# Diff scores in two row groups and six banks, with the transposes of the probabilities moved

## What was changed

The eight diff score tiles of a head are issued as one block, in pairs of one tile of n = 1 and the same tile of n = 2, which use rows 0 to 31 and 32 to 63. They lie in banks 0 to 5; tiles t = 0 and t = 2 of one n share a bank. The transposed probabilities of both attentions use banks 0 to 3. The transposes of p0 come behind the whole second gate tile, and the products with the values in the middle of the third. ScalarE makes all exponentials before it copies the transposes of p0, and VectorE evacuates the latent output (pv1) after the second scans.

```diff
+DIFF_ORDER = ((1, 3), (2, 3), (1, 0), (2, 0), (1, 2), (2, 2), (1, 1), (2, 1))
+LOW = dict(B=0, s0=1, s12=2, a1=3, a2=4)
...
+def score_at(n, t):
+    if n == 0:
+        return t, 0, t
+    return {3: n - 1, 0: n + 1, 2: n + 1, 1: 3 + n}[t], P if t == 2 else 0, 4 + DIFF_ORDER.index((n, t))
...
 # TensorE, turn_p
-                    b = claim_head(pe, f"a{a}t{t}", h)
+                    claim(pe, t, "heads", low(f"a{a}", t, h))
...
 # TensorE, a head
-                scores(dqT[0:32, :], dkT[0:32, :], 1)
+                for n, t in DIFF_ORDER:
+                    b, _, _ = score_at(n, t)
+                    lane = slice(32 * (n - 1), 32 * n)
+                    if t != 2:
+                        claim(pe, b, "heads", score_use(n, t, h)[1])
+                    mm = score(dqT[lane, :], dkT[lane, :], n, t)
+                    if t:
+                        mm.then_inc(full[b], 1)
+                gate_tile(1)
                 turn_p(h, 1, p0, "exp_ready")
-                gate_tile(1, 0, 4)
+                gate_tile(2, 0, 4)
                 weigh_values(h, 1, lambda kb: v_h[:, kb, :])
-                scores(dqT[32:64, :], dkT[32:64, :], 2)
-                gate_tile(1, 4, KD)
-                gate_tile(2)
+                gate_tile(2, 4, KD)
                 turn_p(h, 2, p1, "mix_ready")
...
 # ScalarE, a head
                 take_gate(0)
+                for n, t in DIFF_ORDER:
+                    exp(n, t, (p1, p2)[n - 1])
                 for t in range(TT):
                     take_p(1, t)
-                exps(1, p1)
-                exps(2, p2)
                 take_gate(1)
                 take_gate(2)
...
 # VectorE, a head
                 scans(0)
-                maxima(1, p1, SCALE_B)
-                (reciprocal, product out of pv1 into oa_tok)
-                maxima(2, p2, SCALE_B)
+                for n, t in DIFF_ORDER:
+                    maximum(n, t, (p1, p2)[n - 1], SCALE_B)
                 (mixture of p1 and p2)
                 scans(1)
+                (reciprocal, product out of pv1 into oa_tok)
```

More of the change, by code:

```diff
@@ L137 @@
 )
-HEAD_BANK = dict(q=4, kv=5, d01=6, oa=4, C=7, qT=5, d23=4, kT=6, gate0=7, dq=4, dk=5, a1t0=4, a1t1=5, a1t2=6, a1t3=7,
-                 gate1=4, pv1=5, gate2=6, a2t0=4, a2t1=5, a2t2=7, a2t3=6, pv2=7)
+HEAD_BANK = dict(q=4, kv=5, d01=6, oa=4, C=7, qT=5, d23=4, kT=6, gate0=7, dq=4, dk=5, s1t1=4, s2t1=5, gate1=6, gate2=4,
+                 pv1=5, pv2=7)
 HEAD_FIRST, HEAD_PROJ = ("q", "kv"), ("d01", "oa", "C", "qT", "d23", "kT")
-HEAD_REST = ("gate0", "dq", "dk", "a1t0", "a1t1", "a1t2", "a1t3", "gate1", "pv1", "gate2", "a2t0", "a2t1", "a2t2", "a2t3")
-HEAD_USE, HEAD_COUNT = {}, {b: 4 * HEADS for b in range(4)} | {b: 0 for b in range(4, 8)}
+HEAD_REST = ("gate0", "dq", "dk", "s1t1", "s2t1", "gate1", "gate2", "pv1")
+LOW = dict(B=0, s0=1, s12=2, a1=3, a2=4)
+HEAD_USE, HEAD_COUNT = {}, {b: len(LOW) * HEADS for b in range(4)} | {b: 0 for b in range(4, 8)}
+DIFF_ORDER = ((1, 3), (2, 3), (1, 0), (2, 0), (1, 2), (2, 2), (1, 1), (2, 1))
 def place(name, h):
@@ L168 @@
         place("C", _h - 1)
+for _h in range(HEADS):
+    for _n, _k in LOW.items():
+        for _b in range(4):
+            HEAD_USE[_n, _b, _h] = (_b, len(LOW) * _h + _k)
 for _b in range(8):
@@ L454, in emptied_head, with low, score_use @@
         emptied(eng, b, "heads", u)
+    def low(name, b, h):
+        return HEAD_USE[name, b, h][1]
+    def score_use(n, t, h):
+        b = score_at(n, t)[0]
+        return HEAD_USE[f"s{n}t{t}", h] if b > 3 else HEAD_USE["s0" if n == 0 else "s12", b, h]
     x_d, w_in = t_in["x"], t_in["w_in"]
@@ L696, in turn_p @@
                     pe.wait_ge(raised[ready], at(ready, "heads", {"exp_ready": 12, "mix_ready": 4}[ready] * (h % 2) + t + 1, h // 2))
-                    b = claim_head(pe, f"a{a}t{t}", h)
+                    claim(pe, t, "heads", low(f"a{a}", t, h))
                     for kb in range(t + 1):
-                        mm = pe.transpose(psum[:, b, kb * P:(kb + 1) * P], causal_part(p, t, kb * P, (kb + 1) * P), ident)
-                    mm.then_inc(full[b], 1)
+                        mm = pe.transpose(psum[:, t, kb * P:(kb + 1) * P], causal_part(p, t, kb * P, (kb + 1) * P), ident)
+                    mm.then_inc(full[t], 1)
             def weigh_values(h, a, v):
@@ L705, in weigh_values @@
                 for t in range(TT):
-                    emptied_head(pe, f"a{a}t{t}", h)
+                    emptied(pe, t, "heads", low(f"a{a}", t, h))
                     for kb in range(t + 1):
@@ L730, in _ @@
                         lane = slice(32 * (2 * hh + j), 32 * (2 * hh + j) + 32)
-                        claim(pe, 2 * i + j, "heads", 4 * h)
+                        claim(pe, 2 * i + j, "heads", low("B", 2 * i + j, h))
                         pe.matmul(psum[:, 2 * i + j, :], bT[lane, i, c, :], uT[lane, c, :],
@@ L781, in gate_tile, with score @@
                         mm.then_inc(full[b], 1)
[L783 to L787, removed]
+                def score(q, k, n, t):
+                    b, col, _ = score_at(n, t)
+                    return pe.matmul(psum[:, b, col:col + (t + 1) * P], q[:, t * P:(t + 1) * P], k[:, 0:(t + 1) * P],
+                                     start=True, stop=True)
                 emptied_head(pe, "qT", h)
                 emptied_head(pe, "kT", h)
-                scores(qT[0:96, :], kT[0:96, :], 0)
+                for t in range(TT):
+                    claim(pe, t, "heads", low("s0", t, h))
+                    score(qT[0:96, :], kT[0:96, :], 0, t).then_inc(full[t], 1)
                 gate_tile(0, 0, 4)
@@ L1052, in _ @@
                     for j in range(2):
-                        filled(act, 2 * i + j, "heads", 4 * h)
+                        filled(act, 2 * i + j, "heads", low("B", 2 * i + j, h))
                         if h > 0 and i == 0 and j == 1:
@@ L1068, in _, with exp @@
                 act.drain().then_inc(raised["diff_copied"], 1)
[L1070 to L1075, removed]
+                def exp(n, t, p):
+                    act.wait_ge(raised["max_ready"], at("max_ready", "heads", 12 * hh + score_at(n, t)[2] + 1, c))
+                    act.activation(causal_part(p, t), causal_part(p, t), ACT.Exp, bias=softmax_st[:, n, t:t + 1],
+                                   scale=-1.0, accum_out=softmax_st[:, 3 + n, t:t + 1]).then_inc(raised["exp_ready"], 1)
                 def take_p(a, t):
-                    b = filled_head(act, f"a{a}t{t}", h)
-                    copy(causal_part(pT, t), psum[:, b, 0:(t + 1) * P]).then_inc(free[b], 1)
+                    filled(act, t, "heads", low(f"a{a}", t, h))
+                    copy(causal_part(pT, t), psum[:, t, 0:(t + 1) * P]).then_inc(free[t], 1)
                 def take_gate(j):
@@ L1084, in take_gate @@
                     act.activation(gout[:, (h + j) % 2, :], psum[:, b, :], ACT.Sigmoid, bias=gate_bias[:, j:j + 1]).then_inc(free[b], 1)
-                exps(0, p0)
+                for t in range(TT):
+                    exp(0, t, p0)
                 b = filled_head(act, "dq", h)
@@ L1340, in _, with maximum @@
                 v.sem_inc(raised["diff_ready"], 1)
[L1342 to L1352, removed]
+                def maximum(n, t, p, scale):
+                    b, col, k = score_at(n, t)
+                    filled(v, b, "heads", score_use(n, t, h)[1])
+                    v.sem_inc(tick, 1)
+                    v.tensor_tensor_reduce(out=causal_part(p, t), in0=psum[:, b, col:col + (t + 1) * P],
+                                           in1=const("maskrow")[:, BANK - (t + 1) * P:BANK], scale=-scale, scalar=-NEG,
+                                           op0=ALU.add, op1=ALU.min,
+                                           accum_out=softmax_st[:, n, t:t + 1]).then_inc(raised["max_ready"], 1)
+                    v.wait_ge(raised["max_ready"], at("max_ready", "heads", 12 * hh + k + 1, c))
+                    if n == 0 or t:
+                        v.sem_inc(free[b], 1)
                 def scans(j):
@@ L1357, in scans @@
                     v.wait_ge(raised["rot_ready"], at("rot_ready", "heads", tile + 1, c))
-                    emptied(v, 2 + j, "heads", 4 * h)
+                    emptied(v, 2 + j, "heads", low("B", 2 + j, h))
                     cos, sin, br, bi = rot[:, tile % 2, 0], rot[:, tile % 2, 1], bu[:, tile % 2, 0], bu[:, tile % 2, 1]
@@ L1373, in scans @@
                     v.sem_inc(raised["scan_ready"], 1)
-                maxima(0, p0, SCALE_A)
+                for t in range(TT):
+                    maximum(0, t, p0, SCALE_A)
                 b = filled_head(v, "dk", h)
@@ L1396, in _ @@
                 scans(1)
+                ch.then(v.reciprocal(softmax_st[:, 8, :], softmax_st[:, 3, :]))
+                b = filled_head(v, "pv1", h)
+                ch.then(tt(oa_tok[:, :, hh * 64:hh * 64 + 64], psum[:, b, 0:256].rearrange("p (t n) -> p t n", t=TT),
```

(3 more changed lines are left out.)

## The program it belongs to

```python
def _causal_attention(q, k, v, scale):
    ...
        s = jnp.einsum('bqhd,bkhd->bhqk', qi, k, preferred_element_type=jnp.float32) * scale
        s = jnp.where(kpos[None, :] <= qpos[:, None], s, -1e30)
        p = jax.nn.softmax(s, axis=-1).astype(v.dtype)
        return jnp.einsum('bhqk,bkhd->bqhd', p, v)
...
def _diff_branch(q, k, v, cos, sin, lam, subln, w_out, lambda_init):
    ...
    o = _causal_attention(q1, k1, v, scale) - lam_val.astype(v.dtype) * _causal_attention(q2, k2, v, scale)
```

## Baseline

| | |
|---|---|
| median of three runs | 2507.52 us (2506.32 to 2522.2) |
| the profiled execution | 2504.2 us, its span 2502.3 us |
| TensorE matmul busy, whole span | 2158.1 us (86%) |
| TensorE matmul busy, 62 to 580 us (mostly heads of layer 1) | 505.87 of 518 us, granted clock 0.98 |
| VectorE, ScalarE, GpSimd busy, same stretch | 281.75, 201.11, 238.76 us |
| TensorE matmul waits, 80 to 590 us | 5.4, 3.2, 1.7, 1.2 and 0.6 us |

### Its profile

How to read it: one execution, slowest core, us unless ns; L and a number is a source line. 1 busy time by engine, 2 the same in 40 slices (tenths; PEclk the granted TensorE clock), 3 DMA queues, 4 the chain that set the end, 5 groups by cost and what they waited for, 6 DMA issues and landing times.

```text
span 2502.3 us, 25296 instructions
## 1 busy us (share of the span) xinstructions
PE 2158.1 (86%) x9176; PEld 1127.4 (45%) x9176; DVE 846.6 (34%) x1965; ACT 559.0 (22%) x1135; POOL 584.5 (23%) x522
## 2 busy tenths in 40 slices
PE   5999999989979888888269999999899798888781
PEld 3666666644444332332036666666444433332220
DVE  3466565642331111110343654656323311110103
ACT  1444444410000000000324444444100100000003
POOL 1445554510000000000134465454100000000001
PEclk9999999989969999999689999999899699999896
DMA  6121212251649999999530212123506599999993
GB/s 190 39 68 52 80 39 68 101 223 42 252 168 425 426 426 426 425 425 422 155 115 30 86 50 64 44 63 110 223 34 260 224 425 425 425 426 427 426 382 124
DMA packets 147439, 551.36 MB, mean 220 GB/s; under 512 B 43233, under 2 KB 87009, under 8 KB 121697
## 3 DMA queue, kind: packets, MB, share of 16 engines
q1 hardware_dynamic: 138080, 532.76, 53.8%
q0 software_dynamic: 9216, 16.80, 1.8%
HBM read 526.44 MB, written 39.85 MB: 226 GB/s over the span
## 4 chain that ended last, share of the span: by engine, by line
PE 64%; DMA 27%; DVE 3%; SPq 2%; issue 1%; ACT 1%; POOL 1%; PEldq 1%; POOLq 0%; DVEq 0%; another core or an unknown queue 0%; ACTq 0%
PE psum L779 13%; PE psum L939 11%; DMA sb<-in_moe_w_up 9%; DMA sb<-in_moe_w_down 8%; DMA sb<-in_moe_w_gate 8%; PE psum L845 7%; PE psum L746 7%; PE psum L860 4%; PE psum L786 4%; PE psum L708 3%; PE psum L656 2%; PE psum L841 2%; PE psum L650 2%; PE psum L732 1%; PE psum L755 1%
## 5 line engine op out<-in xcount | busy, mean ns | idle before, releaser
L939 PE MATMUL psum<-sb 128*64 128x512 f32 x3072 | 726.7, 630 | 133.7 <-DMA sb<-in_moe_w_gate 71.0
L939 PEld LDWEIGHTS psum<-sb 128*64 128x64 f32 x3072 | 225.5, 144 | 610.9 <-issue 431.6
L989 ACT COPY sb<-psum 128x512 f32<-128x512 f32 (+5 forms) x436 | 208.7, 519 | 874.9 <-PE psum L962 326.0
L779 PE MATMUL psum<-sb 128*128 128x512 f32 x768 | 345.2, 599 | 0.0
L1557 DVE TENSOR_TENSOR sb<-sb,psum 128x512 f32<-128x512 f32 x32 | 22.0, 688 | 591.5 <-PE psum L939 591.5
L779 PEld LDWEIGHTS psum<-sb 128*128 128x128 f32 x768 | 143.2, 191 | 175.1 <-issue 175.1
L746 PE MATMUL psum<-sb 128*128 128x192 f32 x1024 | 175.3, 327 | 0.0
L845 PE MATMUL psum<-sb 128*128 128x512 f32 x384 | 171.8, 604 | 1.1 <-DVE sb L1409 1.1
L746 PEld LDWEIGHTS psum<-sb 128*128 128x128 f32 x1024 | 165.3, 190 | 1.5 <-issue 1.5
L1723 POOL DMA_INDIRECT sb<-x_mid,row_x x32 | 32.8, 1025 | 557.5 <-DVE row_x L1541 530.0
L1684 POOL TENSOR_TENSOR sb<-sb 128x512 f32<-128x512 f32 x32 | 40.6, 1269 | 377.1 <-DVEq L1373 306.4
(11 more groups left out here) (274 smaller groups left out, 2535.0 us busy)
## 6 DMA issues: line engine op xcount, KB each, us to landing
sb<-in_moe_w_gate SPq DMA_DIRECT2D x64, 2048.0 KB, 36.6
sb<-in_moe_w_up SPq DMA_DIRECT2D x64, 2048.0 KB, 37.6
sb<-in_moe_w_down SPq DMA_DIRECT2D x64, 2048.0 KB, 36.1
sb<-in_w_in SPq DMA_DIRECT2D x16, 1536.0 KB, 6.2
sb<-in_w_in SPq DMA_DIRECT2D x24, 512.0 KB, 6.0
gates_d<-sb SPq DMA_DIRECT2D x48, 256.0 KB, 2.0
sb<-gates_d SPq DMA_DIRECT2D x6, 2048.0 KB, 14.1
sb<-in_ssm_w_glu SPq DMA_DIRECT2D x8, 1024.0 KB, 8.2
```

The costliest lines, as they stand in the source:

```text
L779: mm = pe.matmul(psum[:, b, :], w_gate[:, k, j * P:(j + 1) * P], xT[:, k, :], start=(k == 0), stop=(k == KD - 1))
L939: mm = pe.matmul(psum[half, ebank[stage], :], lhs[:, k, half], w[:, i].rearrange("p k n -> p (k n)")[:, first(k):first(k) + BANK], start=( ...
L989: copy = lambda o, i: act.copy(o, i)
```

## Forecast, written ahead of the run

TensorE was taken to bound the attention stage. Saving 2.3 us in each of 16 heads makes 37 us, with 1 us of waiting back: 2507.5 - 37 + 1 = 2471 us, range 2460 to 2489 us.

## Timing with the edit

Slower: a run takes 1.0% more time than it did.

| | before | after |
|---|---|---|
| median | 2506.92 us (6 runs) | 2537.31 us (6 runs, 2532.57 to 2541.09) |
| ratio, 95% interval | 1 | 1.0102 (1.007 to 1.0134) |
| profiled span | 2502.3 us | 2539.2 us |
| granted clock, 62 to 580 us | 0.98 | 0.93 |
| TensorE busy, 62 to 580 us | 505.87 us | 493.65 us |

The change made the kernel 1.0% slower; a gain of 1.5% had been forecast. First the lines of the page after: TensorE as a whole, its granted clock in 40 slices, and the maxima, whose durations are those of the earlier trace rows. The last line is the clock row of the page before.

The account below looks back on a forecast made before the run.

Parts of the forecast that it names:

- TensorE sets the end in the heads, so block time is path time: Attention stage: TensorE is busy 505.9 of 518 us, so time between block starts is path time, over 16 heads.
- Scores in two row groups at once make 4.7 us into 2.4: Diff scores: 2560 columns at 0.93 ns take 2.4 us instead of 4.7, saving 2.3 us a head, 37 in all.
- The banks of the scores (3 and 4) come free in time, and the copies of the turned p0 too: Bank 3 has about 0.7 us of room, bank 4 1.3 us; copies near 289 have half a gate tile to hide in.
- Almost no waiting comes back: Attention heads: almost none of the gain is lost to new waiting; the sum adds 1 us for the kernel.
- the late evacuation of pv1: Strongest slower case: with copies and maxima also late in every head, some 3.5 us a head more than the 2.3 saved.
- 2527 us: Kernel time forecast for that strongest slower case; slower by over 1% was given a chance of 0.03.
- the room above: Slack before TensorE needs banks: about 0.7 us for bank 3; bank 4 free near 285, needed 1.3 us after 284.9.
- using two row groups at once lowers the clock: Theory B of the follow-up experiments, not in the prediction: clock still falls without the wait, time above 2500 us; no chance given.

## Afterwards

### Why the prediction was wrong

**The main cause.** The changed kernel was slower because, at the end of every even head, TensorE stood 3.4 to 3.7 us before the key and value product until VectorE, late in taking out the latent output (pv1), gave back PSUM bank 5, and then worked at 1.2 GHz for some 12 to 15 us. The eight waits cost 28 us and the lower clock behind them another 52 (6.0 to 7.3 each), together 80 us. With the latent output moved to bank 6 and nothing else, the kernel took 2459.33 us instead of 2537.31, 78 us less, and the ratio to the kernel before went from 1.0102 to 0.9779.

**TensorE sets the end in the heads, so block time is path time.** Right. With the latent output in bank 6 the granted clock in the stretch of the heads was again 0.98, and one pair of heads took 100.3 us instead of the 105.9 before the change.

**Scores in two row groups at once make 4.7 us into 2.4.** Right: 2.36 us for all eight tiles. A smaller gain came beside it, 0.4 us a head at the last transposes, which no longer wait 0.2 us for a bank in their middle. That makes 2.7 us a head against the 2.3 forecast, 44 us for 16 heads. The measured ratio without the waits is 0.9779, against 0.985 forecast. That ratio is 56 us, more than these 44; the two profiled executions (spans of 2502.3 and 2457.3 us) lie 45 us apart, and the kernel before spread from 2500.17 to 2526.54 us in those runs, so what goes beyond the 44 us lies within that spread and was not explained. Half of the gain of the shape came not from alternating the tiles but from putting the two blocks side by side: with the four tiles of n = 1 issued first and then the four of n = 2, also in bank 6, they took 3.54 us.

**The banks of the scores (3 and 4) come free in time, and the copies of the turned p0 too.** Right. TensorE waited for none of them.

**Almost no waiting comes back.** This is the step that failed. The sum put waiting at 1 us in all; it was 28 us, and 80 with the lower clock. The prediction named the late evacuation of pv1 among the ways to a slower kernel, at some 3.5 us a head (its 2527 us is the forecast plus 16 times 3.5, not 3.5 beyond the gain as its words have it), and set it aside since "the room above speaks against it". But that room had been worked out for banks 3 and 4 only, never for bank 5, and all timeline rows were from one odd head, where GpSimd rests while VectorE mixes p1 and p2. In even heads GpSimd builds rotation tables at that time, and both slow down: the four mixing operations took 4.53 instead of 2.64 us, and three products of the scans 1.23 to 1.65 instead of 0.69. This was to be read in the trace before the change, where the mixture of an even head took 4.84 us. The change brought mixture and scans forward into the same stretch of GpSimd (the mixture begins 8.1 us behind the end of the first scans instead of 11.6), so that VectorE lost 4.2 us from the mixture to the evacuation of pv1. With the tables that GpSimd builds in even heads moved behind its next step and nothing else, bank 5 came free 0.7 us before it was needed and the kernel took 2455.23 us. The Trainium skill, SBUF — State Buffer, section "SBUF: two separate sides", says that a VectorE operation with two SBUF inputs and a GpSimd operation that reads SBUF lock one shared port pair against each other. The trace agrees: products with both inputs in SBUF were slowed, and the maxima, with one input in PSUM, took 0.69 us for 512 columns with GpSimd at work too.

**What a wait costs.** The prediction priced a wait at its own length. Here 3.5 us of waiting brought 6.0 to 7.3 us of slower work. In a kernel with the output in bank 5 and the scores not paired (the four tiles of n = 1 ahead of the four of n = 2), waits of 2.23 to 2.46 us were followed by a fall of the clock and waits of 0.55 to 0.60 us were not; this kernel took 2516.91 us, against 2476.31 with the same order and the output in bank 6. The Trainium skill, TensorE: Matmul & The Clock Gate, section "What's actually happening", has the clock at 1.2 GHz when TensorE has been idle and 2.4 GHz when busy. The fall at the waits agrees (granted clock 0.53 from 253 to 266 us). The work behind them agrees less: TensorE was busy for 12.5 us and more without a gap and stayed at 1.2 GHz, and by these traces the clock also fell in gate tiles with no idle time ahead (last section). What was measured decides here.

**The rival, that using two row groups at once lowers the clock,** is ruled out: with all tiles paired and no wait, the clock was 0.98 and the time the 2459.33 us above, while without pairs but with the waits the clock still fell behind them.

### What to carry to other kernels

When a change moves the release of a buffer to another place in an engine's list, work out the time of that release against the next claim for each kind of iteration, even and odd, and not for one. Price a wait of TensorE behind which the clock falls at its length and 5 to 7 us more, in work like that of these heads. The clock fell behind all twelve such waits of 2.23 us and more (eight in the changed kernel, four without pairs) and behind none of the four of 0.60 us or less, nor behind the one of 1.2 us in a layer's first head. And where an engine is late, look at what its neighbour does in that stretch: moving GpSimd's work by some us was worth as much as another bank (2455.23 against 2459.33 us).

### What the runs showed of the hardware that was not expected

- The granted clock fell to its lower level behind waits of 2.23 to 3.7 us and stayed there for up to some 15 us of work without a gap; the state inputs took 3.79 instead of 1.99 us in it.
- The clock also fell with no wait ahead of it, in gate tiles behind unpaired scores: in four heads without pairs and with bank 5 (up to 8.83 instead of 7.13 us), in one head without pairs and with bank 6 (10.08 us; granted clock 0.50 from 170 to 175.9 us), and in one head of each layer of the kernel before (12.26 instead of 10.57 us for one and a half tiles). In the three kernels with pairs (the changed one, bank 6, tables later) every whole gate tile took 7.13 us. No run here explains that.

```profile
127.57 12.26 PE L779 MATMUL psum<-sb 128*128 128x512 f32 x24
...
170.15 10.08 PE L800 MATMUL psum<-sb 128*128 128x512 f32 x16
```

- Score products in different row groups overlap without being alternated: with the four tiles of one row group issued ahead of the four of the other, the second group's first product started 1.19 us into the block, and the block took 3.54 us, where one after the other takes 4.7.
- VectorE's products with both inputs in SBUF and GpSimd's table products, also out of SBUF, slow each other: 0.69 us became 1.23 to 1.65 on VectorE, and the table products took up to 1.60 us where they otherwise take 1.04 to 1.27.
